# First shift and scale in column halves on TensorE, and mixed expert positions with two fixed experts

### What is the reference?

```python
mod = jnp.dot(c, w_ada[l]) + b_ada[l]                      # c: 1 x 1024, w_ada: 1024 x 6144
sh1, sc1, g1, sh2, sc2, g2 = jnp.split(mod, 6, axis=-1)
h = rms_norm(x, norm_mix_g[l]) * (1 + sc1) + sh1           # x: 256 x 1024
proj = h @ w_in[l]                                         # 1024 x 3080
cb, cc, cu, z, xbc, dt_raw = jnp.split(proj, cuts, axis=-1)
y_a = short_conv_mixer(cb, cc, cu, conv_a_w[l])
y_b = ssd_mixer(z, xbc, dt_raw, ...)                       # convolution, scan in chunks of 64
x = x + g1 * (jnp.concatenate([y_a, y_b], axis=-1) @ w_out[l])
h = rms_norm(x, norm_ffn_g[l]) * (1 + sc2) + sh2
# routing: 8 of 64 experts for each token, from 4 of 8 groups; gates from the scores
out = (silu(h @ ws_gate) * (h @ ws_up)) @ ws_down          # shared expert
for e in range(64):                                        # each 1024 x 256, 1024 x 256, 256 x 1024
    out = out + gates[:, e:e + 1] * ((silu(h @ we_gate[e]) * (h @ we_up[e])) @ we_down[e])
x = x + g2 * out
return rms_norm(x, norm_final_g)
```

### What was edited?

The 2048 columns of shift and scale are loaded in halves by columns (512 of each, `first_w`), and TensorE forms them by matmuls against the broadcast `ccol`, four groups of 32 partitions at a time; VectorE adds the bias, a matmul moves the result to columns. Each half modulates four k tiles of `hT`, two on VectorE and two on ScalarE. The dt rows and the first six projections begin with the first four k tiles and are completed with the others. The remaining 4096 columns of `w_ada` come in pieces of 2048 columns and two or three k tiles, still accumulated on VectorE (`ada`). A position kind "mixed" holds one expert of up to 96 and one of up to 32 rows; there are 44 positions in 15 units where there were 48 in 16. Experts 0 and 1 are fixed, the first of the mixed positions 0 and 5 in that order; 62 are streamed.

```diff
@@ -49,36 +49,35 @@
 LASTP = 776
 SLOTW = KD * LASTP
 GU = 2 * KD * FE
-FIXED = 1
-WIDE, NARROW, PAIR = "wide", "narrow", "pair"
-UNITS = ([[WIDE, PAIR, NARROW]]
-         + 4 * [[PAIR, NARROW, WIDE], [NARROW, PAIR, WIDE], [NARROW, PAIR, NARROW]]
-         + 3 * [[NARROW, PAIR, NARROW]])
+FIXED = 2
+WIDE, MIXED, NARROW, PAIR = "wide", "mixed", "narrow", "pair"
+UNITS = [[MIXED, PAIR, NARROW], [PAIR, NARROW, MIXED], [NARROW, NARROW, WIDE], [PAIR, MIXED, PAIR],
+         [NARROW, NARROW, MIXED], [MIXED, PAIR, NARROW], [MIXED, NARROW, NARROW], [NARROW, NARROW, NARROW],
+         [NARROW, NARROW, MIXED], [NARROW, MIXED], [MIXED, NARROW, PAIR], [PAIR, NARROW, PAIR],
+         [NARROW, NARROW, PAIR], [PAIR, NARROW, NARROW], [NARROW, PAIR, NARROW]]
 KIND = [kind for unit in UNITS for kind in unit]
 NPOS = len(KIND)
 UNIT_OF = [i for i, unit in enumerate(UNITS) for _ in unit]
 FIRST_POS = [UNIT_OF.index(i) for i in range(len(UNITS))]
-N_EXP = {WIDE: 1, NARROW: 1, PAIR: 2}
-ROWS = {WIDE: 128, NARROW: 64, PAIR: 32}
+ROWS = {WIDE: [128], MIXED: [96, 32], NARROW: [64], PAIR: [32, 32]}
 EXPERTS = []
-for p, kind in enumerate(KIND):
-    if p < 2 * FIXED and kind == WIDE:
-        EXPERTS.append([p // 2])
-    else:
-        first = max([FIXED - 1] + [q for qs in EXPERTS for q in qs]) + 1
-        EXPERTS.append(list(range(first, first + N_EXP[kind])))
+fixed, ranked = list(range(FIXED)), list(range(FIXED, NE))
+for kind in KIND:
+    first = [fixed.pop(0)] if fixed and kind == MIXED else []
+    EXPERTS.append(first + [ranked.pop(0) for _ in ROWS[kind][len(first):]])
 PROC = [q for qs in EXPERTS for q in qs]
 POS_OF = [p for q in range(NE) for p in range(NPOS) if q in EXPERTS[p]]
-SLOT, USE = [2, 0, 3, 4, 1], [1] * NSLOT
+SLOT, USE = [2, 1, 3, 4, 0], [1] * NSLOT
 for q in range(NSLOT, NE):
     SLOT.append(SLOT[PROC[q - NSLOT]])
     USE.append(USE[PROC[q - NSLOT]] + 1)
-NWIDE = KIND.count(WIDE) - FIXED
-NNARROW = KIND.count(NARROW)
-KIND_OF = [KIND[p] for p in POS_OF]
-RANK = [{WIDE: 0, NARROW: NWIDE, PAIR: NWIDE + NNARROW}[KIND_OF[q]] + KIND_OF[FIXED:q].count(KIND_OF[q])
-        for q in range(FIXED, NE)]
+ROWS_OF = [ROWS[KIND[p]][EXPERTS[p].index(q)] for q, p in enumerate(POS_OF)]
+N_ROWS = {rows: ROWS_OF[FIXED:].count(rows) for rows in (128, 96, 64, 32)}
+N_OVER = {rows: sum(n for more, n in N_ROWS.items() if more > rows) for rows in N_ROWS}
+RANK = [N_OVER[ROWS_OF[q]] + ROWS_OF[FIXED:q].count(ROWS_OF[q]) for q in range(FIXED, NE)]
+MAXE = max(len([q for p in range(NPOS) if UNIT_OF[p] == i for q in EXPERTS[p]]) for i in range(len(UNITS)))
 NCOL = 4
+MODCOL = 256
 SLOT_COL = 256
 PICK_COL = 320
 BIG = 100000.0
...
@@ -88,24 +87,27 @@
 R_END = R_NM + KD
 
 
-A, I, O, S = "ada", "in", "out", "shared"
-LOADS = [(A, 0, 0), (A, 1, 1), (A, 2, 2), (I, 3, 3), (A, 3, 1), (I, 2, 0), (A, 4, 2), (I, 1, 1), (A, 5, 2),
-         (I, 0, 3), (A, 6, 2), (O, 0, 0), (S, 0, 1), (A, 7, 2), (O, 1, 3)]
-FIRST_SLOT = 2
+A, I, O, S, H = "ada", "in", "out", "shared", "first"
+LOADS = [(H, 0, 0), (H, 1, 1), (I, 3, 3), (H, 2, 2), (H, 3, 1), (I, 2, 0), (A, 0, 1), (A, 1, 2), (I, 1, 3),
+         (I, 0, 1), (A, 3, 0), (A, 2, 2), (O, 0, 3), (A, 4, 0), (A, 5, 2), (O, 1, 1), (S, 0, 0)]
+FIRST_K = [(0, 6), (6, 8)]
+ADA_ORDER = [0, 1, 3, 2, 4, 5]
+ADA_COLS = 2 * D
+ADA_K = [(0, 3), (3, 6), (6, 8)]
 OUT_K = [(0, 6), (6, 8)]
...
 LATE = 384
 NQ = len(ORDER)
...
@@ -462,41 +481,45 @@
                 sp.dma_start(down_w(s), wd.rearrange("(p c) n -> p c n", p=P)).then_inc(done, 16)
 
             sp.dma_start(ccol[:], c[0].rearrange("(p k) -> p k", p=P)).then_inc(ccol_in, 16)
-            sp.dma_start(brow, b_ada[0:1, :]).then_inc(bada_in, 16)
-            user = {3: (bias_in_mod, 2)}
-            nada = nin = 0
+            sp.dma_start(X[:], x[0].rearrange("(t p) d -> p t d", p=P)).then_inc(x_in, 16)
+
+            def load_in3(half):
+                k0, k1 = 4 * half, 4 * half + 4
+                sp.dma_start(ring[:, slot_of(load_no(I, 3)), 0:KD * LASTP].rearrange("p (k n) -> p k n", k=KD)[:, k0:k1, :],
+                             w_in[0, :, PIECE * 3:PIECE * 3 + LASTP].rearrange("(k p) n -> p k n", p=P)[:, k0:k1, :]
+                             ).then_inc(in3_in[half], 16)
+
+            user = {}
+            nin = 0
             for n, (what, j, s) in enumerate(LOADS):
-                if s in user:
+                if s in user and what != H:
                     sp.wait_ge(*user[s])
-                if what == A:
-                    nada += 1
-                    user[s] = (ada_acc, nada)
-                    src = w_ada[0, :, PIECE * j:PIECE * j + PIECE].rearrange("(p k) n -> p k n", p=P)
-                    if j < 2:
-                        sp.dma_start(ada_w(n)[:, 0:KD // 2, :], src[:, 0:KD // 2, :]).then_inc(ada_half[j], 16)
-                        sp.dma_start(ada_w(n)[:, KD // 2:KD, :], src[:, KD // 2:KD, :]).then_inc(loaded[s], 16)
-                    elif j == 2:
-                        sp.dma_start(ada_w(n)[:, :, 0:FIRST], src[:, :, 0:FIRST]).then_inc(ada2_first, 16)
-                    else:
-                        sp.dma_start(ada_w(n), src).then_inc(loaded[s], 16)
-                    if j == 0:
-                        sp.dma_start(X[:], x[0].rearrange("(t p) d -> p t d", p=P)).then_inc(x_in, 16)
+                if what == H:
+                    user[s] = (ada_used, 4 if j % 2 else j + 1)
+                    half, (k0, k1) = j // 2, FIRST_K[j % 2]
+                    for sc in range(2):
+                        c0 = D * sc + 512 * half
+                        sp.dma_start(first_w(j)[:, :, sc, :],
+                                     w_ada[0, :, c0:c0 + 512].rearrange("(p k) n -> p k n", p=P)[:, k0:k1, :]
+                                     ).then_inc(first_in[j], 16)
+                    if j == 1:
                         sp.wait_ge(small_issued, 1)
+                    if j == 3:
+                        load_in3(1)
+                elif what == A:
+                    user[s] = (ada_acc, ADA_ORDER.index(j) + 1)
+                    c0, (k0, k1) = 2 * D + ADA_COLS * (j // 3), ADA_K[j % 3]
+                    sp.dma_start(ada_w(n), w_ada[0, :, c0:c0 + ADA_COLS].rearrange("(p k) n -> p k n", p=P)[:, k0:k1, :]
+                                 ).then_inc(loaded[s], 16)
                 elif what == I:
                     nin += 1
                     user[s] = (proj_mm, 6 * nin)
-                    w = LASTP if j == 3 else PIECE
-                    dst = ring[:, s, 0:KD * w].rearrange("p (k n) -> p k n", k=KD)
-                    src = w_in[0, :, PIECE * j:PIECE * j + w].rearrange("(k p) n -> p k n", p=P)
                     if j == 3:
-                        sp.dma_start(dst[:, :, LATE:w], src[:, :, LATE:w]).then_inc(in3_late, 16)
-                        n2 = load_no(A, 2)
-                        sp.dma_start(ada_w(n2)[:, :, FIRST:PIECE],
-                                     w_ada[0, :, PIECE * 2 + FIRST:PIECE * 3].rearrange("(p k) n -> p k n", p=P)
-                                     ).then_inc(loaded[slot_of(n2)], 16)
-                        sp.dma_start(dst[:, :, 0:LATE], src[:, :, 0:LATE]).then_inc(loaded[s], 16)
+                        load_in3(0)
                     else:
-                        sp.dma_start(dst, src).then_inc(loaded[s], 16)
+                        sp.dma_start(ring[:, s, 0:KD * PIECE].rearrange("p (k n) -> p k n", k=KD),
+                                     w_in[0, :, PIECE * j:PIECE * j + PIECE].rearrange("(k p) n -> p k n", p=P)
+                                     ).then_inc(loaded[s], 16)
...
@@ -679,6 +707,15 @@
             act.wait_ge(xnT_ps, 1)
             for b in range(4):
                 act.copy(hT[:, 2 * b:2 * b + 2, :].rearrange("p k n -> p (k n)"), bank(2 + b)).then_inc(xnT_ready, 1)
+            act.wait_ge(xnT_ready, 4)
+            for half in range(2):
+                if half == 1:
+                    act.wait_ge(mod_zero, 1)
+                    act.dma_start(MOD[0:1, 2 * D:6 * D], b_ada[0:1, 2 * D:6 * D]).then_inc(bada_in, 16)
+                act.wait_ge(ab1_ready, half + 1)
+                for k in (4 * half + 1, 4 * half + 3):
+                    act.activation(hT[:, k, :], hT[:, k, :], ACT.Identity, bias=AB1[:, KD + k:KD + k + 1],
+                                   scale=AB1[:, k:k + 1]).then_inc(h1_odd, 1)
...
@@ -849,53 +884,46 @@
                 s = dve_step if s is None else s
                 dve.wait_ge(s, signal(ins, s))
 
-            dve.memset(MOD[:, 0:2 * D], 0.0).then_inc(mod_zero, 1)
-            def ada(j, first_columns=False):
+            def ada(j):
 
                 n = load_no(A, j)
                 w = ada_w(n)
-                c0, c1 = 0, PIECE
-                if j < 2:
-                    dve.wait_ge(ada_half[j], 16)
-                elif first_columns:
-                    dve.wait_ge(ada2_first, 16)
-                    c1 = FIRST
-                else:
-                    dve.wait_ge(loaded[slot_of(n)], loaded_count(n))
```

(207 more changed lines are left out.)

74 lines of the change are left out of this document (37 added, 37 removed).

### What did one profiled run look like?

One profiled execution on the slowest core, in us unless ns is written; L12 is line 12 of the kernel. 1 busy time (PEld: TensorE's weight loads), 2 busy tenths in 40 slices (PEclk: granted clock), 3 DMA queues, 4 the chain that ended last, 5 costly groups with the idle time before them and its releaser, 6 DMA issues.

```text
span 706.9 us, 11349 instructions
## 1 busy us (share of the span) xinstructions
PE 642.9 (91%) x4206; PEld 374.9 (53%) x4206; DVE 293.1 (41%) x775; ACT 130.7 (18%) x278; POOL 43.4 (6%) x223
## 2 busy tenths in 40 slices
PE   0469999999998899999999999999999999997882
PEld 0448886854544555556545565455554555553440
DVE  4649996778274233231332313323233232331115
ACT  3501123031320111111111111111111111111112
POOL 7000000000201000000000000000000000000000
PEclk9999999999999999999999999999999999999997
DMA  7998699724029999999999999999999999999951
GB/s 232 395 386 313 246 353 373 292 108 178 1 86 424 420 421 421 419 421 420 420 421 418 423 420 420 422 420 422 420 419 420 420 420 420 421 420 420 420 228 61
DMA packets 46010, 250.72 MB, mean 355 GB/s; under 512 B 4673, under 2 KB 7809, under 8 KB 20993
## 3 DMA queue, kind: packets, MB, share of 16 engines
q1 hardware_dynamic: 44434, 248.59, 86.6%
q10 hardware_dynamic: 1520, 1.39, 0.6%
HBM read 248.91 MB, written 1.05 MB: 354 GB/s over the span
## 4 chain that ended last, share of the span: by engine, by line
PE 67%; DVE 17%; DMA 12%; issue 1%; ACT 1%; ACTq 1%; SPq 0%; DVEq 0%
PE PS L1529 10%; PE PS L1525 9%; PE PS L1535 9%; PE PS L1508 8%; DVE MOD L871 7%; DMA ring<-in_we_up_dram 7%; PE PS L1583 5%; DMA ring<-in_w_ada_dram 5%; PE PS L1561 5%; PE PS L1557 5%; PE PS L1566 4%; PE PS L1579 2%; PE PS L1544 2%; PE PS L1325 1%; PE PS L1471 1%
## 5 line engine op out<-in xcount | busy, mean ns | idle before, releaser
L1167 DVE SCALAR_TENSOR_TENSOR arena<-arena,gate,PS 128x128 f32<-128x128 f32 (+1 forms) x48 | 17.9, 373 | 176.6 <-ACT arena L786 176.6
L1529 PE MATMUL PS<-ring,arena 128*64 128x256 f32 x736 | 88.4, 391 | 0.0
L1325 PE MATMUL PS<-hT,ring 128*128 128x256 f32 x384 | 84.8, 380 | 0.0
L1325 PEld LDWEIGHTS PS<-hT,ring 128*128 128x128 f32 x384 | 72.5, 190 | 11.1 <-issue 1.6
L1178 DVE TENSOR_TENSOR YLO<-PS,YHI 128x512 fp32r<-128x512 f32 x57 | 39.4, 691 | 93.3 <-ACT YHI L797 93.3
L871 DVE SCALAR_TENSOR_TENSOR MOD<-ring,ccol,MOD 128x768 f32<-128x768 f32 (+2 forms) x72 | 66.9, 930 | 13.1 <-ACT MOD L664 6.7
L1535 PE MATMUL PS<-ring,arena 128*32 128x256 f32 x1024 | 64.4, 403 | 7.5 <-DMA ring<-in_we_up_dram 7.5
L1508 PE MATMUL PS<-G,H2HI 128*128 128x256 f32 (+1 forms) x256 | 69.5, 307 | 1.3 <-ACT arena L777 0.7
L1525 PE MATMUL PS<-ring,arena 128*128 128x512 f32 x144 | 66.4, 612 | 0.6 <-issue 0.6
L1529 PEld LDWEIGHTS PS<-ring,arena 128*64 128x64 f32 x736 | 49.6, 134 | 31.7 <-issue 2.1
L797 ACT CAST YHI<-PS 128x512 fp32r<-128x512 f32 x57 | 33.5, 587 | 169.3 <-PE PS L1561 79.7
(11 more groups left out here) (255 smaller groups left out, 623.5 us busy)
## 6 DMA issues: line engine op xcount, KB each, us to landing
ring<-in_we_gate_dram SPq DMA_DIRECT2D x64, 1024.0 KB, 18.1
ring<-in_we_up_dram SPq DMA_DIRECT2D x64, 1024.0 KB, 20.7
ring<-in_we_down_dram SPq DMA_DIRECT2D x64, 1024.0 KB, 19.3
ring<-in_w_ada_dram SPq DMA_DIRECT2D x5, 3072.0 KB, 11.4
ring<-in_w_in_dram SPq DMA_DIRECT2D x3, 3072.0 KB, 18.0
ring<-in_w_ada_dram SPq DMA_DIRECT2D x4, 1536.0 KB, 15.8
ring<-in_w_out_dram SPq DMA_DIRECT2D x1, 3072.0 KB, 18.7
ring<-in_w_ada_dram SPq DMA_DIRECT2D x1, 2048.0 KB, 26.0
```

Source lines behind the costliest of these rows:

```text
L1325: mm = pe.matmul(PS[:, 2 + q % QB, 0:TOK], w[:, k, (m % 6) * P:(m % 6) * P + P], hT[:, k, :], start=(k == 0), stop=(k == KD - 1))
L1529: m = pe.matmul(PS[64 * c:64 * c + 64, 6, 0:FE].rearrange("p (a n) -> p a n", a=2), xt[:, k, :], gu_cols(w[0], k, c), start=(k == 0), stop ...
```

### How long did it take before?

| | us |
|---|---|
| median of three runs (706.5 to 706.93) | 706.55 |
| the profiled execution's own time | 708.67 |
| its span in the trace | 706.9 |

### Faster or slower?

New time over old: 0.9965, so close to no change.

The kernel after took 704.88 us (median of 20 runs, 701.25 to 706.87) where the kernel before took 706.72 us (706.0 to 708.65) in as many runs: ratio 0.9965, 95% interval 0.9955 to 0.9975. The gain is real and about a tenth of the one forecast. The profiled execution's span went from 706.9 to 703.0 us; the one before took 708.67 us, 2 us above the median of its kernel, and the one after 704.79 us, close to its median, so the two traces lie about 2 us further apart than the medians.

A forecast was written before the change was run, and what follows sets the result against it. TensorE, nearly full until about 165 us, and from about 212 us the expert-weight stream at some 420 GB/s were taken as limits. 706.5 - 16 (front) - 7.5 (second fixed expert) + 1 (held slot) = 684 us; 8 in 10 between 673 and 695.

The forecast's parts named there:

- the front: Work before routing ends: shift and scale move from VectorE sums to TensorE in column halves; routing ends about 16 us earlier.
- the weight stream: Expert weights after routing, some 420 GB/s: stays the limit; holding expert 1's slot until the sixth position costs 1 us.
- the second fixed expert: Loaded while DMA is nearly idle, about 177 to 208 us; one expert fewer streamed after routing, 7.5 us saved.
- TensorE's work per expert falls: Expert stretch after routing: mixed positions serve two experts, 44 positions instead of 48, so the stream remains the limit.
- the dt rows: Ahead of the projections, 5.99 us before: spread over four column groups, they give back another 5 us or so.
- normed near 42 us: Second half's norm: its 12.6 MB are in near 39 us, normed near 42 us, no earlier than before.
- half start: First six projections, 21 us: half of that work, 10.6 us, is done when the second half is normed.
- The fallback for experts with too many tokens: Expert exceeds its smaller position: all 64 experts streamed twice, 960 us more, about 1640 us; strongest way to end slower.

### Why was the prediction wrong?

The forecast was 684 us, 22.5 us faster; the kernel took 704.88 us against 706.72, and the ratio 0.9965 (0.9955 to 0.9975) says 2.5 us. The side was right, the size was not, and the time lies outside the range of 673 to 695 us.

Two terms of the sum failed. The larger miss is the front: routing, forecast to end 16 us earlier, let the first streamed weights start 4.7 us earlier in the traces, 11.3 us less, and with the new front alone the kernel gained only 2.5 us (704.57 us, ratio 0.9965). The other is the weight stream: charged with 1 us, it lost 9.9 us, and that left nothing of the 7.5 us of the second fixed expert. Together they are 20.2 of the 20.9 us between 684 and 704.88. With the stream mended by another order of the positions the time was 700.21 us, still outside the range, so the front alone was enough for the miss.

**The positions gave nothing because their order stopped the weight stream, and that took back all that the second fixed expert saved.** The forecast said that TensorE's work per expert falls, so that the stream of weights remains the limit, and charged 1 us for the slot that the second fixed expert holds. The step from the first to the second failed, and the 1 us with it: the forecast went by the mean. The mean did fall (TensorE busy 642.9 us before, 621.9 us after), but this stream, with five slots to fill ahead, stopped for one stretch. In the units from the seventh to the tenth, which hold eight narrow positions, three mixed ones and no pair, TensorE worked through 14 experts from 414.66 to 528.41 us, 8.1 us each, while the stream brings one in 7.5 us. It fell behind until all slots were held, and SyncE, whose queue goes in order, issued nothing from 529.69 to 544.89 us. The trace lacks 8.4 us of stream there and 1.5 us near 230 us, 9.9 us in all; in three other executions with this order the loss was 7.3 to 9.6 us. The kernel before, with one pair in every unit, had no such stretch.

Four runs show it. With the positions of before in the new kernel the stream ran through at 420 GB/s and the time was 704.57 us, ratio 0.9965 (0.9951 to 0.9978): the whole gain of the change without its positions. With the new positions in the old kernel the hole was there again (138 GB/s from 540 to 550 us) and the time was 708.56 us, ratio 1.0016 (1.0002 to 1.0031). With two units exchanged, so that a pair-narrow-pair unit stands in the narrow run, the hole closed and the time fell to 700.21 us, ratio 0.9896 (0.9874 to 0.9918). With two neighbouring mixed positions merely moved apart the kernel took 704.24 us, ratio 0.9954 (0.9932 to 0.9975), not told apart from the whole change, and 5.8 us of stream were still missing. So the pace of the stretch is the cause, and not that two mixed positions stand side by side.

**The second fixed expert itself was sized about right, as far as the runs show.** The forecast gave it 7.5 us. It was loaded into the idle time before routing ended (its transfer was issued at 177.32 us). With the hole closed the kernel is 0.9965 - 0.9896 = 0.7%, about 4.9 us, below the one with the new front and the old positions, and it still loses 1.9 us of stream; together 6.8 us. The intervals of the two ratios leave 2.3 to 7.3 us for the 4.9, and the second expert was not tried without the mixed positions. The second fixed expert's slot, charged with 1 us, was not tried alone; the dents near 230 us, 1.4 to 2.2 us in six executions with the new positions, are near that size.

**The larger miss: routing ended 4.7 us earlier, not 16 us.** The first streamed weights were issued at 202.18 us, against 206.86. Of the 11.3 us that are missing, 8.1 lie ahead of the seventh projection and 4.9 behind the last one; 1.7 were gained in between. The forecast had this from two sizes: half of six projections, 10.6 us, already done when the second half is normed, and about 5 us from the dt rows, with the second half normed near 42 us.
- The half start is worth something, but by the timed runs about half of what was said. Without it the kernel takes 710.04 us, ratio 1.004 (1.0022 to 1.0058) against 0.9965: 5.3 us, or 3.3 to 7.3 by the two intervals. In the one execution traced, the slowest of its runs, the seventh projection starts 8.7 us later (71.29 instead of 62.55 us).
- The dt rows took 1.26 + 0.57 = 1.83 us where they took 5.99 us: 4.2 us, near the 5.
- The failed step is "normed near 42 us". The second half's scaling starts at 49.58 us, where the whole norm's started at 42.53 us before. The forecast counted the transfers and 3 us of work behind them, and did not put the new work on TensorE's own list: transposes of 3.67 us that start only at 24.38 us, rows of 4.28 + 2.73 + 1.00 = 8.0 us, and the half projections themselves in between. TensorE was nearly full from then on, so little of it was hidden: six projections were done 7.9 us earlier (62.39 against 70.25 us), about half of the 16.
- The transfers were sized right and the work behind them was not. Without the half start TensorE began the second half's rows when their weights were in, at 38.50 us, near the 39 us of the forecast; the scaling then started at 46.57 us, 8.1 us later and not 3, in an execution whose granted clock was 0.56 to 0.69 there. With the eight bias loads taken off ScalarE's queue, so that ScalarE starts at 6.39 instead of 16.84 us, TensorE waits for the first weights until 23.07 us and the seventh projection and the first streamed weights come only 2.1 us earlier (702.1 us, ratio 0.9936, 0.9912 to 0.996).
- Behind the projections some of the gain was lost again, which the forecast did not look at. The last projection ended 9.6 us earlier (136.99 against 146.60 us). Then the output projection waited 8.14 us for its last weights, which are loaded into the slot that the last projection leaves, and TensorE stood idle for 4.7 us of it; before, 5.3 us lay between the two, filled with other matmuls. It began at 151.89 us before and at 145.30 now, 6.6 us earlier. Two matmul rows of 1.72 us moved between its parts, and it ended 5.0 us earlier. What that wait alone costs was not tried: VectorE's column sums, which these rows need, end at 159.99 us, so with an earlier output projection the rows might have waited for them.

**What held.** A mixed position cost TensorE no more than a wide one: the 64 gate and up matmuls of its four column groups end in 7.39 us, and the 16 of a wide position, over as many columns, in 7.37 us.

```profile
297.44 7.37 PE L1597 MATMUL PS<-ring,arena 128*128 128x512 f32 x16
...
510.88 7.39 PE L1601 MATMUL PS<-ring,arena 128*32 128x512 f32 x64
```

The Trainium skill, page "TensorEngine Tiling (Array Packing)", section "Key Properties", says that different tiles can do their weight loads and matmuls in parallel; this trace agrees, with four times the matmuls in the same time. The fallback for experts with too many tokens, named as the way to lose, did not run: by the forecast's own estimate its 128 experts would have added some 960 us.

Open is why the runs of the kernel after spread more than those of before (701.25 to 706.87 against 706.0 to 708.65 us); with the new front and the old positions they spread less (704.13 to 705.56 us).

### What carries over to other kernels?

Where a stream of weights and the engine that uses them are within a few per cent of each other, count the work per transfer over every stretch of unlike steps, not the mean: 14 experts at 8.1 us against 7.5 us of stream filled all five slots and stopped a stream whose engine was fast enough on average. When work moves to an engine so that another is relieved, write that engine's list from its first instruction with its own start time; a wait that the new work was to fill may be gone by then. And put work of unlike pace into alternation before trimming it: exchanging two units brought more (0.7%) than the whole new front (0.35%).

### What did the runs show of the hardware?

Eight transfers of 1 KB, each broadcast to 32 partitions, held ScalarE's queue for 10.45 us, 1.3 us each, where the five plain parameter loads ahead of them took 0.31 to 0.65 us each; on SyncE's queue the eight took 11.00 us. Whether their shape or the transfers already under way made them long is not shown: in the kernel after, the issues of shift and scale's weights between 1.8 and 30.6 us took from 0.46 to 8.19 us each.

```profile
6.36 10.45 ACTq L692 DMA_DIRECT2D arena<-in_b_ada_dram  x8
```

```profile
7.14 11.00 SPq L509 DMA_DIRECT2D arena<-in_b_ada_dram  x8
```

TensorE's granted clock was 0.56 from 33 to 41 us in the kernel without the half start, where TensorE had waited for weights until 38.50 us, so it spent part of that time at 1.2 GHz and not at 2.4. The same 24 half-projection matmuls at 35 to 43 us took 5.38 us in one execution and 7.06 us in another, at granted clocks of 1.00 and 0.79 over 33 to 41 us. The seventh projection started 1.9 us later in the second of these (64.40 against 62.55 us).
